# RMS-norm and transpose per 128-token block, placed after each block's residual, in an encoder-layer kernel on eight cores

## The chip, the cores and the metric

The kernel runs on all eight cores of one Trainium2 chip as one program. Each core works on its own data and no core exchanges data with another. The metric is device time in microseconds (us) of the slowest core.

## What is computed

One encoder layer over x of shape (4, 4096, 1024): a half-step SwiGLU FFN, three parallel mixers on one normalised input, and a second half-step FFN. Each sub-layer has an RMS norm before it and one after it.

```python
def rmsnorm(x, g):
    return x * rsqrt(mean(x * x, -1) + EPS) * g
def swiglu(h, w_gate, w_up, w_down):
    return (silu(h @ w_gate) * (h @ w_up)) @ w_down

h = rmsnorm(x, ffn1_pre)
x = x + 0.5 * rmsnorm(swiglu(h, ffn1_w_gate, ffn1_w_up, ffn1_w_down), ffn1_post)
h = rmsnorm(x, mix_pre)
q, k, v, gu, gv, qm = split(h @ w_in)
# branch 1: attention over all 4096 tokens, 8 query and 2 key/value heads of 64
# branch 2: gelu(gu) times a 128-token spatial mix of rmsnorm(gelu(gv))
# branch 3: 4-head cross-attention into 256 memory tokens
merged = sum over the branches r of sigmoid(h @ w_branch_gate[r] + b[r]) * branch_r
x = x + rmsnorm(merged @ w_out, mix_post)
h = rmsnorm(x, ffn2_pre)
x = x + 0.5 * rmsnorm(swiglu(h, ffn2_w_gate, ffn2_w_up, ffn2_w_down), ffn2_post)
```

D_MODEL is 1024, D_FF 2816. Two cores share one batch element: each does the first FFN and the keys and values for all 4096 tokens, and everything else for its own 2048 tokens.

## The kernel before

Tokens are worked on in tiles of 512, four blocks of 128. The program has two loops. Loop A runs over eight tiles: norm, first FFN (`ffn_tile`), norm again, keys and values. Loop B runs over the core's own four tiles: norm, the mixers, output projection, norm, second FFN.

**The order of work.** `Sched` holds one list of operations. Each says which engine runs it, what it reads and what it writes. Each engine takes its own operations in the order of that list, one behind the other, and waits on semaphores where an operand comes from another engine or a DMA. So the order in which the Python calls `S.add` is the order of each engine's queue. Weight loads are issued by POOL, loads of x, stores and rope tables by SP.

**The norm** (`norm_to_hT`, L217 to L242) takes four blocks at a time. ACT squares and sums each block (L220), then one square root for all four (L211), DVE takes the reciprocal (L214) and scales the four blocks into `htok` (L225). TensorE (PE) then transposes, for each of eight slices k of 128 channels, the four blocks into one PSUM buffer `pb` (L235), and DVE multiplies them by the gain into `hT[:, k]` (L239).

**The FFN** (`ffn_tile`, L260). Gate and up matmuls go over 11 weight slabs in three buffers `wsl` (L273), with SiLU on ACT (L278) and the product on DVE (L280). Then comes, for each block b, a down projection of 44 matmuls (L289) into one of the two `pb` buffers, and `post_norm_residual` (L246): ACT squares the PSUM result (L249), square root (L211), reciprocal (L214), scale by the gain (L254), add to x (L257). I call the four down projections dn(0) to dn(3).

**Around it.** In loop A the keys and values follow (L462 and L472, I call them KV) with `rope_norm`, and the next tile's first norm comes behind them. In loop B the output projection is L710, 16 matmuls for each block, each followed by `post_norm_residual`. The gate loop ahead of it (L665 to L701) has for each of 24 steps q 8 gate matmuls (L679) and 4 projection matmuls (L682), in two PSUM buffers `pa`. `ensure_loaded` (L396), called at the start of a tile, loads the blocks of x into a ring of six buffers `xr`.

Of the kernel before, what the change touches and what calls it, by code (L numbers as in the profile page):

```python
# [103 lines left out]
def build_program(stage="full"):  # L104
# [32 lines left out]
    with ExitStack() as es:  # L137
# [121 lines left out]

        def ffn_tile(which, xaps, xres, gp, gres):  # L260
            wgv, wuv = kview(wg[which]), kview(wu[which])
# [21 lines left out]
            for b in range(4):  # L283
                p = nxt("pb", 2)

                def dn(e, b=b, p=p):
                    for a in range(2):
                        for j in range(NJ):
                            i = e.matmul(pb[p][:, a, :], lhsT=AT[:, j, b * 128:(b + 1) * 128],  # L289
                                         rhs=wd[:, j, a * 512:(a + 1) * 512], start=(j == 0), stop=(j == NJ - 1))  # L290
                    return i
                S.add("pe", dn, reads=[f"at{j}" for j in range(NJ)] + ["wd"], writes=[f"pb{p}"])
                post_norm_residual(pb[p], f"pb{p}", xaps[b], xres[b], gp, gres)

        def load_wd(which):
# [109 lines left out]
        if stage == "full":  # L405
            for b in range(2):
                dma("sp", tbuf[b][:, :], mem[b * 128:(b + 1) * 128, :], [], [f"tbuf{b}"], f"tbuf{b}")
            norm_to_hT([tbuf[0][:, :], tbuf[1][:, :]], ["tbuf0", "tbuf1"], 24, nblk=2)
            s0 = load_slab(kview(w_mkv)[:, :, 0:512], lambda s: ws_slab[s])
# [29 lines left out]
        for ti, blks in enumerate(tilesA):  # L439
# [3 lines left out]
            xs = [xres(g) for g in blks]  # L443
            norm_to_hT(xa, xs, 0)
            ffn_tile(0, xa, xs, gpost[0], "gpost0")
            if own:
                for b in range(4):
                    r0 = ti * TT + b * 128
                    dst = x1s if stage == "full" else out
                    o = dma("sp", dst[r0:r0 + 128, :], xa[b], [xs[b]], [f"x1s{ti * 4 + b}", f"stq{b}"], f"x1st{b}")  # L450
                    store_ops.append(o)
            if stage != "full":
                continue
            norm_to_hT(xa, xs, 8)
            c = load_rope_tile(ti * TT)
# [29 lines left out]
        if stage == "full":  # L485
# [9 lines left out]
            for tb, blks in enumerate(tilesB):  # L495
# [3 lines left out]
                xs = [xres(g) for g in blks]  # L499
                norm_to_hT(xa, xs, 8)  # L500
                c = load_rope_tile(tb * TT)
# [163 lines left out]
                for cc in range(8):  # L665
                    for r in range(3):
# [4 lines left out]
                        if q % 8 == 0:  # L671
                            pslot = load_slab(w_pr.rearrange("(k p) n -> p k n", p=128)[:, :, (q // 8) * 1024:
                                                                                        (q // 8 + 1) * 1024],
                                              lambda s: ws_proj[s])
                        p = nxt("pa", 2)

                        def mmg(e, q=q, r=r, p=p, gslot=gslot, pslot=pslot):
                            for k in range(8):
                                e.matmul(pa[p][:, 0, :], lhsT=ws_slab[gslot][:, k, (q % 4) * 128:(q % 4 + 1) * 128],  # L679
                                         rhs=hT[:, k, :], start=(k == 0), stop=(k == 7))  # L680
                            for k in range(4):
                                i = e.matmul(pa[p][:, 1, :], lhsT=ws_proj[pslot][:, k, (q % 8) * 128:(q % 8 + 1) * 128],  # L682
                                             rhs=brT[r][:, k, :], start=(k == 0), stop=(k == 3))
                            return i
                        S.add("pe", mmg, reads=[f"ws{gslot}a", f"ws{pslot}a"] + HT_ALL + brres[r], writes=[f"pa{p}"])
                        g = nxt("sgi", 2)
                        S.add("act", lambda e, p=p, g=g, q=q: e.activation(out=sg[g][:, :], in_=pa[p][:, 0, :],  # L687
                                                                           func=AF.Tanh, bias=hb[:, q:q + 1], scale=0.5),
                              reads=[f"pa{p}", "hb"], writes=[f"sg{g}"])
                        dst = macc if r == 0 else mtmp  # L690
                        dres = "mx0" if r == 0 else "mx1"
                        S.add("dve", lambda e, p=p, g=g, dst=dst: e.scalar_tensor_tensor(  # L692
                            out=dst, in0=sg[g][:, :], scalar=1.0, in1=pa[p][:, 1, :], op0=ALU.add, op1=ALU.mult),
                            reads=[f"sg{g}", f"pa{p}"], writes=[dres])
                        if r == 1:
# [8 lines left out]
                for b in range(4):  # L704
# [10 lines left out]
                    post_norm_residual(pb[p], f"pb{p}", xa[b], xs[b], gpost[1], "gpost1")  # L715
                norm_to_hT(xa, xs, 16)
                ffn_tile(1, xa, xs, gpost[0], "gpost0")
                for b in range(4):
                    r0 = tb * TT + b * 128
                    o = dma("sp", out[r0:r0 + 128, :], xa[b], [xs[b]], [f"out{tb * 4 + b}", f"osq{b}"], f"ost{b}")  # L720
                    store_ops.append(o)

        S.finalize()
# [120 lines left out]
```

How the kernel before makes its waits and increments, by code:

```python
    def emit(self, eng_name, eng, esems, dsems, final_wait=()):  # L75
        ops = self.ops
        known = {}
        def wait_for(d):
            dop = ops[d]
            if dop["dma_key"] is not None:
                sem, val, key = dsems[dop["dma_key"]], dop["dma_val"], ("d", dop["dma_key"])
            else:
                sem, val, key = esems[dop["eng"]], dop["semval"], ("e", dop["eng"])
            if known.get(key, 0) >= val:
                return
            eng.wait_ge(sem, val)
            known[key] = val
        for op in ops:
            if op["eng"] != eng_name:
                continue
            for d in sorted(op["need"]):
                wait_for(d)
            ins = op["fn"](eng)
            if op["dma_key"] is not None:
                ins.then_inc(dsems[op["dma_key"]], 16)
            elif op["signal"]:
                ins.then_inc(esems[eng_name], 1)
        for d in final_wait:
            wait_for(d)
```

## Time and profile before

| what | value |
|---|---|
| median of 2 runs | 3487.63 us (3484.58 to 3490.67) |
| the profiled execution's own time | 3491.06 us |
| its span (core 1, the slowest) | 3489.5 us |
| spans of all cores | 3470.3 to 3489.5 us |
| PE busy (matmul) | 2659.8 us, 76% |
| ACT / DVE / POOL busy | 1106.6 / 1006.2 / 300.8 us |
| mean granted TensorE clock | 0.886 |

All eight cores do the same amount of work and end within 20 us of each other, so one core's trace stands for all. PE is the busiest engine by far, and the idle time on PE is what can be won or added. The granted clock is a share of TensorE's full speed. Its records take two values, 1.00 (2.4 GHz) and 0.50 (1.2 GHz).

How the rows of windows read: the stretch in us from the span's start, its length, then busy us (and instructions) of PE, PE's weight loads, DVE, ACT and POOL, then the mean granted clock, the DMA engines' busy share and GB/s. In a timeline a row has start, duration, engine, line, operation, what is written and read, and in brackets the idle time before it with what ended it.

### The profile page before, as it was taken

The numbers are of one execution on the slowest core, as the hardware profiler recorded it, in microseconds if no ns is written. First come the engines' busy times: TensorE is split into PE (matmuls) and PEld (weight loads), VectorE is DVE, ScalarE is ACT, GpSimd is POOL, SyncE is SP. The second block draws the span as 40 slices with busy tenths as digits, with TensorE's granted clock in tenths as the row PEclk, the third lists the DMA queues.
The fourth block names the chain that finished last, engine by engine and source line by source line (L and its number), as shares of the span: only waits on it lengthen the run. The fifth ranks groups of instructions, "written<-read, shape, count | busy, mean of one in ns | idle before, by whom it ended". The sixth has DMA issues, their size and how long they took to land.

```text
span 3489.5 us, 34714 instructions; the slowest of 8 cores (3470.3 to 3489.5 us)
## 1 busy us (share of the span) xinstructions
PE 2659.8 (76%) x11832; PEld 1123.0 (32%) x11832; DVE 1006.2 (29%) x1319; ACT 1106.6 (32%) x1518; POOL 300.8 (9%) x353
## 2 busy tenths in 40 slices
PE   1979797878879795687778687778687778587778
PEld 1434343333334342222333222333222333222333
DVE  2131313232232313413322513322512322512332
ACT  0121212211121211386121386121386121386121
POOL 1201011110101010000010000010000010000010
PEclk7989898989889897799889799889799889799889
DMA  9939496886859395500587300587310577310574
GB/s 166 144 78 133 89 123 98 110 120 92 100 84 116 67 109 112 90 10 7 87 102 130 53 15 7 85 101 124 59 18 7 85 98 116 58 19 7 85 94 76
DMA packets 369882, 285.53 MB, mean 82 GB/s; under 512 B 7728, under 2 KB 341680, under 8 KB 369712
## 3 DMA queue, kind: packets, MB, share of 16 engines
q0 software_dynamic: 351216, 227.69, 50.6%
q1 hardware_dynamic: 18496, 55.62, 4.9%
q8 instruction: 101, 1.65, 0.2%
q14 instruction: 69, 0.57, 0.1%
HBM read 489.98 MB, written 16.78 MB: 145 GB/s over the span
## 4 chain that ended last, share of the span: by engine, by line
PE 53%; DMA 16%; ACT 12%; DVE 9%; issue 8%; another core or an unknown queue 1%; POOL 0%; DVEq 0%; ACTq 0%; SPq 0%; POOLq 0%
PE pa L273 18%; PE pb L289 13%; DMA wsl<-wu 10%; ACT mx L594 8%; PE pa L679 5%; PE pb L602 3%; PE pa L682 2%; DMA wsl<-w_pr 2%; PE pa L590 2%; PE pb L603 2%; PE pa L588 2%; PE pb L710 2%; DVE htok L225 1%; PE pb L235 1%
## 5 line engine op out<-in xcount | busy, mean ns | idle before, releaser
L273 PE MATMUL pa<-hT,wsl 128*128 128x512 bf16 x4224 | 952.7, 388 | 75.8 <-DMA wsl<-wu 64.7
L273 PEld LDWEIGHTS pa<-hT,wsl 128*128 128x128 bf16 x4224 | 415.9, 99 | 609.9 <-issue 145.1
L594 ACT ACTIVATE mx<-pa 128x1024 bf16<-128x1024 f32 x512 | 501.4, 1022 | 101.4 <-PE pa L590 99.5
L289 PE MATMUL pb<-wd,AT 128*128 128x512 bf16 x2112 | 457.8, 379 | 19.6 <-DVE AT L280 19.6
L280 DVE TENSOR_TENSOR AT<-sg,pa 128x512 bf16<-128x512 f32 x264 | 181.5, 687 | 857.8 <-ACT sg L278 857.8
L278 ACT ACTIVATE sg<-pa 128x512 f32<-128x512 f32 x264 | 157.7, 597 | 742.9 <-PE pa L273 742.8
L235 PE MATMUL pb<-ident,htok 128*128 128x128 bf16 x784 | 100.5, 302 | 282.8 <-DVE htok L225 258.8
L289 PEld LDWEIGHTS pb<-wd,AT 128*128 128x128 bf16 x2112 | 205.8, 98 | 271.5 <-issue 25.2
L602 PE MATMUL pb<-mx,VA 128*128 128x512 bf16 x512 | 194.6, 380 | 103.4 <-ACT mx L594 102.0
L679 PE MATMUL pa<-hT,wsl 128*128 128x512 bf16 x768 | 202.1, 411 | 78.5 <-DMA wsl<-w_pr 77.8
L202 POOL DMA_DIRECT2D wsl<-wg x132 | 115.8, 877 | 1361.0 <-PE pa L273 812.9
L249 ACT ACTIVATE junk<-pb 128x1024 bf16<-128x1024 f32 x64 | 65.5, 1024 | 494.6 <-PE pb L289 404.1
L588 PE MATMUL pa<-AT,KT 128*128 128x512 bf16 x512 | 195.3, 381 | 1.6 <-ACT AT L579 1.6
L590 PE MATMUL pa<-vn,KT 128*128 128x512 bf16 x512 | 195.6, 382 | 0.0
L603 PE MATMUL pb<-mx,VB 128*128 128x512 bf16 x512 | 195.1, 381 | 0.0
L214 DVE RECIPROCAL rs<-sd 128x1 f32<-128x1 f32 (+2 forms) x105 | 17.4, 166 | 605.9 <-ACT sd L211 605.9
L235 PEld LDWEIGHTS pb<-ident,htok 128*128 128x128 bf16 x784 | 70.0, 129 | 315.9 <-issue 310.2
L616 DVE COPY tbuf<-pb 128x1024 f32<-128x1024 f32 x16 | 19.6, 1225 | 503.2 <-PE pb L603 503.2
L687 ACT ACTIVATE sg<-pa,hb 128x512 f32<-128x512 f32 x96 | 66.0, 687 | 300.8 <-PE pa L682 293.4
L602 PEld LDWEIGHTS pb<-mx,VA 128*128 128x128 bf16 x512 | 49.1, 96 | 319.1 <-issue 319.1
L679 PEld LDWEIGHTS pa<-hT,wsl 128*128 128x128 bf16 x768 | 79.1, 104 | 187.9 <-issue 112.0
L692 DVE SCALAR_TENSOR_TENSOR mx<-sg,pa 128x512 f32<-128x512 f32 x96 | 65.9, 687 | 224.3 <-ACT sg L687 224.3
(116 smaller groups left out, 2079.1 us busy)
## 6 DMA issues: line engine op xcount, KB each, us to landing
wsl<-wg POOLq DMA_DIRECT2D x132, 512.0 KB, 10.2
wsl<-wu POOLq DMA_DIRECT2D x132, 512.0 KB, 12.5
wsl<-w_bg POOLq DMA_DIRECT2D x24, 1024.0 KB, 8.8
xr<-xin SPq DMA_DIRECT2D x32, 512.0 KB, 7.3
wsl<-w_pr POOLq DMA_DIRECT2D x12, 1024.0 KB, 9.2
wd<-wd POOLq DMA_DIRECT2D x4, 2816.0 KB, 28.0
wsl<-w_kkv POOLq DMA_DIRECT2D x8, 1024.0 KB, 14.0
x1s<-xr SPq DMA_DIRECT2D x16, 512.0 KB, 2.7
```

Source lines behind the costliest of these rows:

```text
L202: return S.add(q, lambda e: e.dma_start(out=out_ap, in_=in_ap), reads=reads, writes=writes, dma_key=key)
L235: i = e.transpose(out=pt[:, b * 128:(b + 1) * 128], in_=htok[:, b, k * 128:(k + 1) * 128], identity=ident[:, :])
L273: i = e.matmul(pa[p][:, a, :], lhsT=ws_gu[s][:, a, k, c * 128:(c + 1) * 128], rhs=hT[:, k, :], start=(k == 0), stop=(k == 7))
L278: S.add("act", lambda e, p=p, g=g: e.activation(out=sg[g][:, :], in_=pa[p][:, 0, :], func=AF.Silu), reads=[f"pa{p}"], writes=[f"sg{g}"])
L280: S.add("dve", lambda e, p=p, g=g, j=j: e.tensor_tensor(out=AT[:, j, :], in0=sg[g][:, :], in1=pa[p][:, 1, :], op=ALU.mult), reads=[f"sg{g} ...
L289: i = e.matmul(pb[p][:, a, :], lhsT=AT[:, j, b * 128:(b + 1) * 128], rhs=wd[:, j, a * 512:(a + 1) * 512], start=(j == 0), stop=(j == NJ - 1))
L588: e.matmul(pa[p][:, 0, :], lhsT=KT[:, kb * 128:(kb + 1) * 128], rhs=AT[:, hp, :], start=True, stop=True)
L590: return e.matmul(pa[p][:, 1, :], lhsT=KT[:, kb * 128:(kb + 1) * 128], rhs=vn[:, hp, :], start=True, stop=True)
L594: S.add("act", lambda e, p=p, pi=pi: e.activation(out=mx[:, pi, :], in_=pa[p][:, :, :].rearrange("p a n -> p (a n)"), func=AF.Exp, scale=S ...
L602: e.matmul(pb[po][:, 0, :], lhsT=VA[:, kb, :], rhs=mx[:, pi, 0:512], start=st_, stop=sp_)
L603: return e.matmul(pb[po][:, 1, :], lhsT=VB[:, kb, :], rhs=mx[:, pi, 512:1024], start=st_, stop=sp_)
L679: e.matmul(pa[p][:, 0, :], lhsT=ws_slab[gslot][:, k, (q % 4) * 128:(q % 4 + 1) * 128], rhs=hT[:, k, :], start=(k == 0), stop=(k == 7))
```

## The change

A new function `norm_block` does the norm, the transposes and the gain for one block of 128 tokens. It replaces `norm_to_hT` everywhere. `ffn_tile` takes a function `after_block` that it calls behind each block's residual. In loop A that function stores the block, runs `norm_block` for the keys' and values' norm and loads a later block of x (`refill`). In loop B's output projection `norm_block` is called in the loop over blocks, and the store and `refill` follow each block of the second FFN. The gate loop takes four PSUM buffers in turn and not two. The gain is now one DVE operation for a block (a tensor by tensor product with the gain broadcast along the tokens), where it was one for each k.

```diff
+        def norm_block(xap_b, xres_b, b, gcol0):
+            c = next_stat(1)
+            S.add("act", lambda e: e.activation(out=junk[:, :], in_=xap_b, func=AF.Square, scale=1.0 / 32.0,
+                                                accum_out=st[:, c:c + 1]),
+                  reads=[xres_b], writes=["junk", f"st{c}"])
+            rstd_cols(c, 1)
+            S.add("dve", lambda e: e.tensor_scalar(out=htok[:, b, :], in0=xap_b, scalar1=rs[:, c:c + 1],
+                                                   scalar2=None, op0=ALU.mult),
+                  reads=[xres_b, f"rs{c}"], writes=[f"htok{b}"])
+            p = nxt("pa", 2)
+            pt = pa[p][:, 0, :].bitcast(BF16)
+
+            def tr(e):
+                for k in range(8):
+                    i = e.transpose(out=pt[:, k * 128:(k + 1) * 128], in_=htok[:, b, k * 128:(k + 1) * 128],
+                                    identity=ident[:, :])
+                return i
+            S.add("pe", tr, reads=[f"htok{b}", "ident"], writes=[f"pa{p}"])
+            S.add("dve", lambda e: e.tensor_tensor(
+                out=hT[:, :, b * 128:(b + 1) * 128], in0=pt.rearrange("p (k n) -> p k n", k=8),
+                in1=cols[:, gcol0:gcol0 + 8].unsqueeze(2).to_broadcast([128, 8, 128]), op=ALU.mult),
+                reads=[f"pa{p}", "cols"], writes=HT_ALL)
...
-        def ffn_tile(which, xaps, xres, gp, gres):
+        def ffn_tile(which, xaps, xres, gp, gres, after_block=None):
...
                 post_norm_residual(pb[p], f"pb{p}", xaps[b], xres[b], gp, gres)
+                if after_block is not None:
+                    after_block(b)
...
+        def refill(ti, b):
+            tgt = (ti + 1, b + 2) if b < 2 else (ti + 2, b - 2)
+            if tgt[0] < len(all_tiles):
+                g = all_tiles[tgt[0]][tgt[1]]
+                if g not in loaded:
+                    load_block(g)
+                    loaded.add(g)
...
-            norm_to_hT(xa, xs, 0)
-            ffn_tile(0, xa, xs, gpost[0], "gpost0")
-            if own:
-                for b in range(4):
+            for b in range(4):
+                norm_block(xa[b], xs[b], b, 0)
+
+            def after_a(b, ti=ti, own=own, xa=xa, xs=xs):
+                if own:
...
+                if stage == "full":
+                    norm_block(xa[b], xs[b], b, 8)
+                refill(ti, b)
+            ffn_tile(0, xa, xs, gpost[0], "gpost0", after_block=after_a)
...
-            norm_to_hT(xa, xs, 8)
...
-                        p = nxt("pa", 2)
+                        pt4, pres = [(pa[0], "pa0"), (pa[1], "pa1"), (pb[0], "pb0"), (pb[1], "pb1")][q % 4]
...
                     post_norm_residual(pb[p], f"pb{p}", xa[b], xs[b], gpost[1], "gpost1")
-                norm_to_hT(xa, xs, 16)
-                ffn_tile(1, xa, xs, gpost[0], "gpost0")
-                for b in range(4):
+                    norm_block(xa[b], xs[b], b, 16)
+
+                def after_b(b, tb=tb, ti=ti, xa=xa, xs=xs):
...
+                    refill(ti, b)
+                ffn_tile(1, xa, xs, gpost[0], "gpost0", after_block=after_b)
```

**PE at the end of the FFN in loop A.** In the rows below a name left of the arrow is written, those on the right are read; buffer numbers are part of the names; xN is N instructions in a row. Before (L273 gate and up, L289 down, L235 transposes):

```order
L273 MATMUL pa1<-hT,wsl0 128x512 x16
L289 MATMUL pb0<-wd,AT 128x512 x44
L289 MATMUL pb1<-wd,AT 128x512 x44
L289 MATMUL pb0<-wd,AT 128x512 x44
L289 MATMUL pb1<-wd,AT 128x512 x44
L235 MATMUL pb0<-ident,htok 128x128 x4
L235 MATMUL pb1<-ident,htok 128x128 x4
```

In the changed kernel (L296 gate and up, L312 down, L260 transposes, L500 the keys):

```order
L296 MATMUL pa1<-hT,wsl0 128x512 x16
L312 MATMUL pb0<-wd,AT 128x512 x44
L260 MATMUL pa0<-ident,htok 128x128 x8
L312 MATMUL pb1<-wd,AT 128x512 x44
L260 MATMUL pa1<-ident,htok 128x128 x8
L312 MATMUL pb0<-wd,AT 128x512 x44
L260 MATMUL pa0<-ident,htok 128x128 x8
L312 MATMUL pb1<-wd,AT 128x512 x44
L260 MATMUL pa1<-ident,htok 128x128 x8
L500 MATMUL pa0<-hT,wsl1 128x512 x16
```

The 32 transposes stood behind all four down projections. Now each block's eight stand between its own down projection and the next one.

**PE at the output projection in loop B.** Before, L710 is the projection and L273 the second FFN's gate and up:

```order
L682 MATMUL pa<-AT,wsl 128x512 x4
L710 MATMUL pb<-wsl,AT 128x512 x64
L235 MATMUL pb<-ident,htok 128x128 x32
L273 MATMUL pa<-hT,wsl 128x512 x352
L289 MATMUL pb<-wd,AT 128x512 x176
```

In the changed kernel the projection is L750:

```order
L721 MATMUL pb1<-AT,wsl2 128x512 x4
L750 MATMUL pb0<-wsl1,AT 128x512 x8
L750 MATMUL pb0<-wsl2,AT 128x512 x8
L260 MATMUL pa0<-ident,htok 128x128 x8
L750 MATMUL pb1<-wsl1,AT 128x512 x8
L750 MATMUL pb1<-wsl2,AT 128x512 x8
L260 MATMUL pa1<-ident,htok 128x128 x8
L750 MATMUL pb0<-wsl1,AT 128x512 x8
```

The 64 projection matmuls in a row are now four groups of 16, each with its block's eight transposes behind it.

**DVE at the first norm of the next tile in loop A,** behind the keys' and values' last operations. Before:

```order
L476 CAST VA<-pb1 128x4x64
L480 CAST VB<-pb1 128x4x64
L214 RECIPROCAL rs<-sd 128x4
L225 TENSOR_SCALAR htok<-xr,rs 128x1024 x4
L239 TENSOR_SCALAR hT<-pb0,cols_sb 128x512
L239 TENSOR_SCALAR hT<-pb1,cols_sb 128x512
```

In the changed kernel (L252 scales the block, L264 applies the gain to the transposed block):

```order
L514 CAST VA<-pb1 128x4x64
L518 CAST VB<-pb1 128x4x64
L214 RECIPROCAL rs<-sd 128x1
L252 TENSOR_SCALAR htok<-xr,rs 128x1024
L264 TENSOR_TENSOR hT<-pa1,cols_sb 128x8x128
L214 RECIPROCAL rs<-sd 128x1
L252 TENSOR_SCALAR htok<-xr,rs 128x1024
L264 TENSOR_TENSOR hT<-pa0,cols_sb 128x8x128
```

The four scalings stood together ahead of the eight gain operations. Now each block's scaling stands behind the block before's gain operation, which reads what PE transposed.

## Rows read from the trace of the kernel before

**Rows 1.** Windows, loop A, third tile: down projections, gap behind, gap behind KV
```profile
493.71:531.86 38.15, 38.15 (x176) 17.15 (x176) 8.02 (x9) 5.24 (x10) 0.66 (x1) 1.00 0.41 80
531.86:547.53 15.67, 4.05 (x32) 2.89 (x33) 9.23 (x16) 6.01 (x12) 0.00 (x0) 0.57 0.57 180
...
555.93:570.80 14.87, 4.05 (x32) 2.91 (x33) 12.11 (x20) 3.66 (x7) 1.75 (x2) 0.57 0.58 71
```
**Rows 2.** Windows, loop B, third tile: output projection, gap, gap behind the second FFN
```profile
2802.17:2820.00 17.83, 16.69 (x64) 6.70 (x64) 6.89 (x9) 5.24 (x10) 0.00 (x0) 0.85 0.34 47
2820.00:2835.78 15.78, 4.05 (x33) 2.90 (x33) 10.28 (x17) 6.01 (x12) 3.51 (x4) 0.64 1.01 134
...
2957.14:2978.82 21.68, 4.33 (x33) 2.89 (x34) 9.41 (x16) 6.01 (x12) 0.00 (x0) 0.59 0.28 98
```
**Rows 3.** Waits of PE: line <- what ended the wait: us, times, longest
```profile
PE pb L235 <- DVE htok L225: 258.8, 25, 17.2
...
PE pa L679 <- DMA wsl<-w_pr: 77.8, 8, 10.1
...
PE pa L679 <- DVE mx L692: 0.6, 3, 0.2
```
**Rows 4.** Timeline, end of third FFN, loop A: start, us, engine, operation [idle before]
```profile
504.66 1.28 ACT L211 ACT_TABLE_LOAD   x1
505.95 0.20 ACT L211 ACTIVATE sd<-st 128x1 f32<-128x1 f32 x1
...
531.96 1.02 ACT L249 ACTIVATE junk<-pb 128x1024 bf16<-128x1024 f32 x1 [8.09 <-PE pb L289]
...
535.12 1.23 DVE L257 TENSOR_TENSOR xr<-xr,tbuf 128x1024 f32<-128x1024 f32 x1
```
**Rows 5.** Timeline, the norm behind it, up to the first KV matmul
```profile
536.98 1.06 ACT L220 ACTIVATE junk<-xr 128x1024 bf16<-128x1024 f32 x1
...
538.81 2.74 DVE L225 TENSOR_SCALAR htok<-xr,rs 128x1024 bf16<-128x1024 f32 x4
...
541.70 1.01 PE L235 MATMUL pb<-ident,htok 128*128 128x128 bf16 x8 [9.84 <-DVE htok L225]
...
542.39 0.91 DVE L239 TENSOR_SCALAR hT<-pb,cols_sb 128x512 bf16<-128x512 bf16 x2 [0.84 <-PE pb L235]
...
546.37 0.91 DVE L239 TENSOR_SCALAR hT<-pb,cols_sb 128x512 bf16<-128x512 bf16 x2 [0.41 <-PE pb L235]
...
547.53 5.39 PE L462 MATMUL pa<-hT,wsl 128*128 128x512 bf16 x16 [0.85 <-DVE hT L239]
```
**Rows 6.** Timeline, DVE at the first norm of the fourth tile
```profile
561.69 0.17 DVE L214 RECIPROCAL rs<-sd 128x4 f32<-128x4 f32 x1
561.97 2.74 DVE L225 TENSOR_SCALAR htok<-xr,rs 128x1024 bf16<-128x1024 f32 x4
```
**Rows 7.** Groups by line: busy us, mean ns of one, idle before
```profile
L257 DVE TENSOR_TENSOR xr<-xr,tbuf 128x1024 f32<-128x1024 f32 x64 | 78.4, 1225 | 6.7
...
L225 DVE TENSOR_SCALAR htok<-xr,rs 128x1024 bf16<-128x1024 f32 x96 | 65.8, 748 | 2.6
```
**Rows 8.** Timeline, PE resuming after a wait in loop B
```profile
3000.61 3.57 PE L532 MATMUL pa<-hT,wsl 128*128 128x512 bf16 x8 [8.71 <-DVE vn L522]
3003.97 0.63 PE L535 MATMUL pa<-wsT_sb,vn 128*128 128x128 bf16 x4
```
**Rows 9.** Windows: an idle PE, then two stretches right behind idle times
```profile
1464.41:1469.28 4.87, 0.00 (x1) 0.03 (x1) 4.62 (x4) 0.64 (x2) 0.00 (x0) 0.50 1.17 213
1469.29:1472.77 3.48, 3.48 (x9) 1.28 (x10) 2.02 (x3) 0.00 (x0) 0.00 (x0) 0.50 0.44 82
...
2241.58:2247.59 6.01, 6.01 (x15) 2.10 (x16) 0.00 (x0) 0.64 (x1) 0.00 (x0) 0.50 0.88 147
```
**Rows 10.** Timeline, ACT behind the first block of an output projection
```profile
2808.44 1.02 ACT L249 ACTIVATE junk<-pb 128x1024 bf16<-128x1024 f32 x1 [16.47 <-PE pb L710]
```
**Rows 11.** Timeline, the first matmul of loop B's first tile
```profile
1401.78 4.94 PE L509 MATMUL pb<-wsl,hT 128*128 128x512 bf16 x16 [22.98 <-DMA wsl<-w_gv]
```

More of the change, by code:

```diff
@@ L407, in build_program @@
                 dma("sp", tbuf[b][:, :], mem[b * 128:(b + 1) * 128, :], [], [f"tbuf{b}"], f"tbuf{b}")
-            norm_to_hT([tbuf[0][:, :], tbuf[1][:, :]], ["tbuf0", "tbuf1"], 24, nblk=2)
+            for b in range(2):
+                norm_block(tbuf[b][:, :], f"tbuf{b}", b, 24)
             s0 = load_slab(kview(w_mkv)[:, :, 0:512], lambda s: ws_slab[s])
@@ L499, in build_program @@
                 xs = [xres(g) for g in blks]
-                norm_to_hT(xa, xs, 8)
+                for b in range(4):
+                    norm_block(xa[b], xs[b], b, 8)
                 c = load_rope_tile(tb * TT)
@@ L674, in build_program, with mmg @@
                                               lambda s: ws_proj[s])
[L675 to L677 removed]
+                        pt4, pres = [(pa[0], "pa0"), (pa[1], "pa1"), (pb[0], "pb0"), (pb[1], "pb1")][q % 4]
+                        def mmg(e, q=q, r=r, pt4=pt4, gslot=gslot, pslot=pslot):
                             for k in range(8):
[L679 removed]
+                                e.matmul(pt4[:, 0, :], lhsT=ws_slab[gslot][:, k, (q % 4) * 128:(q % 4 + 1) * 128],
@@ L680, in mmg @@
                                          rhs=hT[:, k, :], start=(k == 0), stop=(k == 7))
                             for k in range(4):
-                                i = e.matmul(pa[p][:, 1, :], lhsT=ws_proj[pslot][:, k, (q % 8) * 128:(q % 8 + 1) * 128],
+                                i = e.matmul(pt4[:, 1, :], lhsT=ws_proj[pslot][:, k, (q % 8) * 128:(q % 8 + 1) * 128],
                                              rhs=brT[r][:, k, :], start=(k == 0), stop=(k == 3))
                             return i
-                        S.add("pe", mmg, reads=[f"ws{gslot}a", f"ws{pslot}a"] + HT_ALL + brres[r], writes=[f"pa{p}"])
+                        S.add("pe", mmg, reads=[f"ws{gslot}a", f"ws{pslot}a"] + HT_ALL + brres[r], writes=[pres])
@@ L686, in build_program @@
                         g = nxt("sgi", 2)
-                        S.add("act", lambda e, p=p, g=g, q=q: e.activation(out=sg[g][:, :], in_=pa[p][:, 0, :],
-                                                                           func=AF.Tanh, bias=hb[:, q:q + 1], scale=0.5),
-                              reads=[f"pa{p}", "hb"], writes=[f"sg{g}"])
+                        S.add("act", lambda e, pt4=pt4, g=g, q=q: e.activation(out=sg[g][:, :], in_=pt4[:, 0, :],
+                                                                               func=AF.Tanh, bias=hb[:, q:q + 1],
+                                                                               scale=0.5),
+                              reads=[pres, "hb"], writes=[f"sg{g}"])
@@ L690, in build_program @@
                         dst = macc if r == 0 else mtmp
                         dres = "mx0" if r == 0 else "mx1"
-                        S.add("dve", lambda e, p=p, g=g, dst=dst: e.scalar_tensor_tensor(
-                            out=dst, in0=sg[g][:, :], scalar=1.0, in1=pa[p][:, 1, :], op0=ALU.add, op1=ALU.mult),
-                            reads=[f"sg{g}", f"pa{p}"], writes=[dres])
+                        S.add("dve", lambda e, pt4=pt4, g=g, dst=dst: e.scalar_tensor_tensor(
+                            out=dst, in0=sg[g][:, :], scalar=1.0, in1=pt4[:, 1, :], op0=ALU.add, op1=ALU.mult),
+                            reads=[f"sg{g}", pres], writes=[dres])
```

## The prediction

> **What bounds the kernel now.** I read the spans of the cores first (one program, equal spans), then the waits of PE, then windows over one tile of each loop, then the timeline inside the gaps. PE is the engine that is waited for. Within the down projections it runs without a pause at the full clock: 176 matmuls of 128x512 in 38.15 us, 0.217 us each, 9.5 us for a block [rows 1]. Its largest wait is for `htok`, 258.8 us over 25 norms [rows 3]. In loop A each tile has two such gaps. Between dn(3) and KV lie 15.7 us, between KV and the next gate and up 14.9 us [rows 1]. In loop B there are 15.8 us between output projection and second FFN, and 21.7 us behind the second FFN [rows 2]. These four gaps are what the change aims at. What it puts in their place is decided by the order on PE, shown above: the transposes of block b now stand ahead of the down projection of block b+1, and they need the end of a chain that only begins when dn(b) has ended.
>
> **The stall at each block.** I follow that chain from the end of dn(b), with the durations of today's last block. ACT starts on the PSUM result 0.10 us after the last down matmul (531.86 to 531.96). The residual is added 4.39 us after that start (531.96 to 535.12 plus 1.23) [rows 4]. Handing on to ACT takes some 0.1. From the start of the square over x to the start of the scaling it takes 1.83 us (536.98 to 538.81), a scaling 0.75, and PE starts 0.15 after its end (541.55 to 541.70) [rows 5, 7]. That sums to 7.3 us from the end of dn(b) to the first transpose of block b. Before, only the last block paid this, because dn(b+1) ran beside the chain of block b. Behind the waiting transposes in PE's queue stand the 44 matmuls of dn(b+1). ACT and DVE have nothing else then, they wait for dn(b+1) in turn.
>
> The first block pays more: the square root needs another table than SiLU or tanh, and the load takes 1.28 us [rows 4]. Today dn(1) hides it. The Trainium skill, page "ScalarE: Activation LUTs", section "What ACT_TABLE_LOAD costs", puts a switch at 2.66 us, the load and a drain of 1.38. Here the root starts 0.01 us behind the load's end (505.94 to 505.95) [rows 4], so I count 1.3; by the page the twelve exposed loads would add another 16 us, and the sum below would come to 3840.
>
> **The clock.** Behind its longer waits PE resumes at the lower level. A wait of 4.87 us lay wholly at a granted clock of 0.50 (1.2 GHz), to which it had fallen before, and the clock stayed there for 3.48 us of the work behind it; behind a longer wait it stayed for 6.01 us [rows 9]. At that level eight 128x512 matmuls took 3.36 us (3000.61 to 3003.97), 0.42 each, against 0.217 [rows 1, 8]. No row shows a wait of 7.3 us, only shorter and longer ones. I take the middle of the two, 4.8 us at the low level after each stall. Eight transposes of 128 columns cost a quarter of eight 0.42's, 0.9 us (the row of eight shows 1.01 with its tail [rows 5]). The other 3.9 us hold 9.3 matmuls that each take 0.2 longer: dn(b+1) takes 11.4 us and not 9.5.
>
> **Loop A, end of the FFN.** dn(0) 9.5; stall 7.3 + 1.3 + 0.9 = 9.5; dn(1) 11.4; stall 8.2; dn(2) 11.4; stall 8.2; dn(3) 11.4. Then the last block: 7.3 to the transposes, 1.1 to the gain operation (today 0.69 for four transposes [rows 5], four more add 0.43), 1.2 for that operation, 0.25 to PE (547.28 to 547.53 [rows 5]), 9.9 in all. No row shows this operation, a product of a bf16 PSUM block with a broadcast. The nearest are a tensor by tensor add of 1024 columns, 1.225 us [rows 7], and two 512-column gain operations of today, 0.91 [rows 5]; I take the first, which has the same operation and length. Sum 79.5 us, against 38.15 + 15.67 = 53.8 before: +25.7. This holds for seven tiles, **+180**. In the eighth, what follows dn(3) is hidden: PE sits idle 22.98 us for `w_gv` [rows 11], which is queued behind the reload of `wd`, and that waits for dn(3). Only the stalls between blocks count there: 9.5 + 9.5 + 3 x 11.4 + 2 x 8.2 = 69.6 against 38.2, **+31**.
>
> **The first norm of the next tile.** Here x is there already and the chain on ACT runs ahead. But DVE takes scaling and gain by turns now, and each gain operation waits for PE. For one block: 0.28 from reciprocal to scaling [rows 6], 0.75, 0.15, 1.1, 1.2, so 3.5 us, and four times that is 14.0 plus 0.25 to PE. Before, from the same reciprocal (561.69) to the first gate matmul (570.80) it took 9.1 us [rows 1, 6]. +5.1, seven times: **+36**. The first tile's waits for weights anyway.
>
> **Behind the second FFN** the same norm follows dn(3) with 4.5 us of residual, 14.0 and 0.25: 18.7 us against 21.7 [rows 2, 4]. `refill` brings the blocks earlier, so today's wait for them is gone. -2.9, three times: **-9**.
>
> **Output projection.** A block's 16 matmuls take 9.3 x 0.42 + 6.7 x 0.217 = 5.4 us behind a stall; the first takes 6.2 as today (2802.17 to 2808.44 less 0.1 [rows 2, 10]). 6.2 + 9.5 + 5.4 + 8.2 + 5.4 + 8.2 + 5.4 + 9.9 = 58.2 against 17.83 + 15.78 = 33.6. +24.6, four times: **+98**.
>
> **At nothing.** Four PSUM buffers in the gate loop: PE waited there 0.6 us for DVE, and 77.8 for `w_pr` [rows 3], which more PSUM does not bring. The stores and loads on SP are as many as before, 512 KB each; in loop A the loads now stand between the stores and ahead of the rope table, all inside the longer tail. POOL's queue is unchanged; its slabs get more time, not less.
>
> **Sum.** 180 + 31 + 36 - 9 + 98 = +336. The profiled execution took 3491 us, so 3827; it lies 3.4 above the median, so **3824 us**, 9.6% slower.
>
> **Rivals.**
> - *The clock stays at full speed.* A stall then costs 2.3 less (1.9 and half of the transposes), 36 times: 3740. Against it, the wait of 8.71 us and the shorter one of 4.87 both ended at the low level [rows 8, 9].
> - *The clock stays low through the whole down projection*, since PE now works and waits by turns. dn(b) 18.5 and not 11.4, 24 times, and 6.7 against 5.4, 12 times: +186, 4010. Against it, unbroken work brought the full clock back within 6.01 us [rows 9], and a down projection is unbroken for longer.
> - *Not slower: PE goes past the waiting transposes* and takes dn(b+1) first. Then only the last block's chain shows: 9.9 for 15.7 in seven tiles (-41) and for 15.8 four times (-24), with +36 and -9 as above: 3450, within 2%. It is decided by whether dn(1) begins within 0.2 us of dn(0)'s end. Against it: PE idled in 25 norms ahead of waiting transposes [rows 3], though nothing but work that depends on them stood behind. The Trainium skill, page "TensorE: Matmul & The Clock Gate", section "Step-by-step: what each phase is for", says that weight loads alone are pulled ahead and matmuls stay in program order; no row here shows it with independent work behind.
> - That the change does not do what it says, overlap the next stage with the FFN's tail, is the forecast itself.
>
> **How the numbers follow.** The forecast 0.88, clock full 0.04, clock low throughout 0.03, PE goes past 0.03, something else 0.02. Bounds of the forecast: gain operation 0.91 for 1.2, 51 exposed times, -16; low clock 3.48 or 6.01 us for 4.8, 36 times, -23 or +21; transposes 1.01 for 0.86, 76 times, +11; and 0.1 us an engine handover seven times in each of 36 stalls, +-25, an allowance of mine. Together 3760 to 3881. I widen that by some ten us on both sides, to **3750 to 3895**, for DMA waits in gate and up that I can't place. Two per cent is about what a measurement of this kernel tells from no change. Faster by more than that 0.01, within it 0.04, slower 0.95.
>
> **What would show it.** The timeline of the FFN's end in loop A must show 7 to 7.6 us of idle PE ahead of L260 behind each L312 group, 8.3 to 9 for the first, released by L252. The granted clock must be 0.50 for 3.5 to 6 us behind it. From dn(0) to KV some 79 us, from KV's end to gate and up some 20. L264 near 1.2 us. The wait of L260 for L252 should be the largest on PE, over 400 us. If dn(1) follows dn(0) at once, the forecast is wrong at its root; if L264 or the clock differ, only the size is.

## The result and the profile after

The changed kernel takes **3820.4 us**, median (12 runs), against 3496.1 us for the kernel before on the same chips (10 runs; 3487.6 in the runs shown ahead). The ratio is **1.0936**, with a 95% interval of 1.0916 to 1.0955: 9.4% slower, some 326 us. In some executions of any kernel here the cores of one die show a lower granted clock and take longer: the two medians are over all executions, while the ratios and rows in this document are from executions or dies without that.

The page of the changed kernel: span, busy time by engine, and PE's busy tenths and granted clock in 40 slices.

```profile
span 3818.8 us, 34413 instructions; the slowest of 8 cores (3780.8 to 3818.8 us)
...
PE 2692.6 (71%) x11603; PEld 1145.9 (30%) x11832; DVE 1051.6 (28%) x1290; ACT 1118.1 (29%) x1591; POOL 301.1 (8%) x353
...
PE   2858585858585858548766868658778659677758
...
PEclk7969797979797979769988989879899879899879
```

PE's busy share went from 76% to 71%. The slices alternate 8 and 5 through loop A: 8 is gate and up, 5 the end of the FFN with what follows it. The waits of PE (line <- what ended the wait: us, times, longest) name the place:

```profile
PE pa L260 <- DVE htok L252: 549.8, 98, 15.3
```

The same wait was 258.8 us in 25 norms [rows 3]. So PE waits some 290 us more for the normed blocks, in four times as many pieces. The span grew by 329.3 us (3489.5 to 3818.8). The third FFN's end in loop A, on PE's timeline (start, us, engine, operation, [idle before]):

```profile
556.84 9.66 PE L312 MATMUL pb<-wd,AT 128*128 128x512 bf16 x44 [1.63 <-DVE AT L303]
575.07 1.01 PE L260 MATMUL pa<-ident,htok 128*128 128x128 bf16 x8 [8.58 <-DVE htok L252]
...
576.31 10.18 PE L312 MATMUL pb<-wd,AT 128*128 128x512 bf16 x43 [0.22 <-issue]
593.78 1.01 PE L260 MATMUL pa<-ident,htok 128*128 128x128 bf16 x8 [7.30 <-DVE htok L252]
595.01 11.05 PE L312 MATMUL pb<-wd,AT 128*128 128x512 bf16 x43 [0.22 <-issue]
613.36 1.01 PE L260 MATMUL pa<-ident,htok 128*128 128x128 bf16 x8 [7.29 <-DVE htok L252]
614.59 11.50 PE L312 MATMUL pb<-wd,AT 128*128 128x512 bf16 x43 [0.22 <-issue]
633.38 1.01 PE L260 MATMUL pa<-ident,htok 128*128 128x128 bf16 x8 [7.29 <-DVE htok L252]
636.37 4.82 PE L500 MATMUL pa<-hT,wsl 128*128 128x512 bf16 x15 [1.97 <-DVE hT L264]
```

These are the rows that answer to [rows 1]: 176 down matmuls without a pause, then one gap of 15.7 us. Now PE stands still behind every block, 8.6 us and then 7.3 us three times, and dn(b+1) takes longer than the 9.66 us of dn(0). The rows of x43 and x15 lack the record of their first matmul (44 and 16 are issued), which is what the 0.22 us of "issue" stand for: these groups begin some 0.4 us before the start that is shown (experiment four's trace has them), so dn(1) to dn(3) take 10.6 to 11.9 us. What PE waits for is the chain of one block. Here is the one behind dn(1), on ACT and DVE, up to the gain operation:

```profile
586.58 1.02 ACT L272 ACTIVATE junk<-pb 128x1024 bf16<-128x1024 f32 x1 [12.78 <-PE pb L312]
...
588.36 1.28 DVE L277 SCALAR_TENSOR_TENSOR tbuf<-pb,rs,gpost 128x1024 f32<-128x1024 f32 x1
589.75 1.23 DVE L280 TENSOR_TENSOR xr<-xr,tbuf 128x1024 f32<-128x1024 f32 x1
591.07 1.06 ACT L248 ACTIVATE junk<-xr 128x1024 bf16<-128x1024 f32 x1 [3.08 <-DVE xr L280]
...
592.88 0.75 DVE L252 TENSOR_SCALAR htok<-xr,rs 128x1024 bf16<-128x1024 f32 x1
...
594.90 1.23 DVE L264 TENSOR_TENSOR hT<-pa,cols_sb 128x1024 bf16<-128x1024 bf16 x1 [1.26 <-PE pa L260]
```

Nine steps in a row on two engines (the roots and reciprocals are left out above) lead to the end of the scaling, and ACT too was idle for 12.78 us before them. No engine is the bound here, each waits for the next. The stages, from the starts of their first matmuls on PE in the two traces:

| stage | before, us | after, us | times | sum, us | predicted |
|---|---|---|---|---|---|
| loop A, dn(0) to KV | 53.8 | 80.2 (79.5 to 81.3) | 7 | +185 | +180 |
| eighth tile, dn(0) to loop B | 101.0 | 132.8 | 1 | +32 | +31 |
| next tile's first norm, from KV's last matmuls to gate and up | 16.8 | 22.2 | 7 | +37 | +36 |
| loop B, dn(0) to the next tile | 59.8 | 56.7 | 3 | -9 | -9 |
| output projection to gate and up | 33.6 | 58 | 4 | +98 | +98 |
| the keys' stage | | 0.9 shorter | 7 | -6 | 0 |
| gate and up, all twelve | 1001.3 | 995.4 | 1 | -6 | 0 |

The sum is +331, and the spans differ by 329. The missing first matmuls move up to 0.4 us from one stage to the next, without touching the sum. In traces that have them, dn(0) to KV takes 80.0 us in the mean (experiment four) and the first norm 21.8 (experiment six), +183 and +35. The two rows forecast at 0 are taken up below.

### The profile page after: what moved, and what is told of

Read it like the earlier page. It is cut to its first block, busy times and chain, and to the rows that moved or that the text cites. A ratio compares the mean times of both kernels' runs of the same rounds, so it can differ in the third digit from the quotient of the medians.

```text
span 3818.8 us, 34413 instructions; the slowest of 8 cores (3780.8 to 3818.8 us)
## 1 busy us (share of the span) xinstructions
PE 2692.6 (71%) x11603; PEld 1145.9 (30%) x11832; DVE 1051.6 (28%) x1290; ACT 1118.1 (29%) x1591; POOL 301.1 (8%) x353
## 4 chain that ended last, share of the span: by engine, by line
PE 54%; ACT 13%; DMA 12%; DVE 11%; issue 8%; another core or an unknown queue 1%; POOL 0%; DVEq 0%; ACTq 0%; POOLq 0%; SPq 0%
PE pa L296 19%; PE pb L312 13%; ACT mx L633 7%; DMA wsl<-wu 7%; PE pa L718 3%; PE pb L641 3%; PE pa L260 2%; PE pb L750 2%; PE pb L718 2%; DMA wsl<-w_pr 2%; DVE htok L252 2%; DVE tbuf L277 2%; PE pa L629 2%; PE pb L642 2%; DVE xr L280 2%
## 5 line engine op out<-in xcount | busy, mean ns | idle before, releaser
L296 PE MATMUL pa<-hT,wsl 128*128 128x512 bf16 x4133 | 944.9, 388 | 83.9 <-DMA wsl<-wu 56.5
L296 PEld LDWEIGHTS pa<-hT,wsl 128*128 128x128 bf16 x4224 | 417.1, 100 | 609.0 <-issue 143.5
L312 PE MATMUL pb<-wd,AT 128*128 128x512 bf16 x2071 | 495.8, 402 | 26.4 <-DVE AT L303 20.4
L260 PE MATMUL pa<-ident,htok 128*128 128x128 bf16 x784 | 99.1, 306 | 549.8 <-DVE htok L252 549.8
L312 PEld LDWEIGHTS pb<-wd,AT 128*128 128x128 bf16 x2112 | 217.5, 104 | 300.4 <-issue 85.7
L214 DVE RECIPROCAL rs<-sd 128x1 f32<-128x1 f32 x178 | 28.6, 161 | 819.6 <-ACT sd L211 819.6
L260 PEld LDWEIGHTS pa<-ident,htok 128*128 128x128 bf16 x784 | 75.7, 137 | 583.9 <-issue 583.9
L718 PE MATMUL pa<-hT,wsl 128*128 128x512 bf16 x384 | 111.5, 443 | 79.7 <-DMA wsl<-w_pr 79.7
L264 DVE TENSOR_TENSOR hT<-pa,cols_sb 128x1024 bf16<-128x1024 bf16 x98 | 120.0, 1225 | 124.2 <-PE pa L260 124.2
L248 ACT ACTIVATE junk<-xr 128x1024 bf16<-128x1024 f32 x96 | 100.7, 1049 | 155.8 <-DVE xr L280 148.4
L750 PE MATMUL pb<-wsl,AT 128*128 128x512 bf16 x252 | 87.7, 524 | 44.1 <-DMA wsl<-w_out 43.2
## 6 DMA issues: line engine op xcount, KB each, us to landing
wsl<-wu POOLq DMA_DIRECT2D x132, 512.0 KB, 12.1
```

What stands on the lines that cost most here:

```text
L260: i = e.transpose(out=pt[:, k * 128:(k + 1) * 128], in_=htok[:, b, k * 128:(k + 1) * 128], identity=ident[:, :])
L296: i = e.matmul(pa[p][:, a, :], lhsT=ws_gu[s][:, a, k, c * 128:(c + 1) * 128], rhs=hT[:, k, :], start=(k == 0), stop=(k == 7))
L718: e.matmul(pt4[:, 0, :], lhsT=ws_slab[gslot][:, k, (q % 4) * 128:(q % 4 + 1) * 128], rhs=hT[:, k, :], start=(k == 0), stop=(k == 7))
L750: i = e.matmul(pb[p][:, a, :], lhsT=AT[:, k, b * 128:(b + 1) * 128], rhs=ws_slab[sl][:, k, :], start=(k == 0), stop=(k == 7))
```

## The experiments

Expectations were written before the runs and say "after" for the changed kernel. Ratios are against the kernel before.

**One: only the place in the queue.** The changed kernel, with the transposes and the gain of block b listed behind dn(b+1), or behind the next block's projection. Each operation is the same.

```diff
 def norm_block(..., gcol0, lag=False):
     ...                       # square, root, reciprocal, scaling: as before
+    if lag:
+        return
+    norm_tail(b, gcol0)       # the transposes and the gain operation
 ...
     S.add("pe", dn, ...)
+    if after_down is not None and b > 0:
+        after_down(b - 1)     # norm_tail(b - 1, 8)
     post_norm_residual(...)
```

> The changed kernel with one thing moved: the eight transposes and the gain operation of block b are listed one block later, behind the next block's down projection (or output projection). All instructions are the same, and ACT and DVE do the same work. Theory (the place in PE's queue costs the time): at the FFN's end in loop A the chain of 7.3 us, 8.6 for the first block, fits beside a down projection of 9.5 us. From dn(0) to KV it takes 38.2 + 2 x 0.5 + 10.3 = 49.4 us and not 80.2 (-30.8, seven tiles, and -30.5 in the eighth); at the output projection the 3.5 us of the next block cover only part of the chain, and from its start to gate and up it takes some 41.5 us and not 58.1 (-16.6, four times). Sum -312: 3500 us, within 1% of the kernel before. PE's wait for htok falls from 550 to about 260 us. Rival (norming by single blocks costs in itself, with its extra square roots, reciprocals and the 1.2 us gain operation, wherever the transposes stand): over 3700 us.

Measured: ratio 1.0024 (1.0003 to 1.0046). dn(0) to KV 49.0 us, output projection to gate and up 39.8 to 41.5 us. PE's timeline at a loop A tile's end, and PE's wait:

```profile
486.43 19.15 PE L317 MATMUL pb<-wd,AT 128*128 128x512 bf16 x88 [1.63 <-DVE AT L308]
505.42 0.61 PE L265 MATMUL pa<-ident,htok 128*128 128x128 bf16 x8
505.86 9.66 PE L317 MATMUL pb<-wd,AT 128*128 128x512 bf16 x44
...
532.84 1.01 PE L265 MATMUL pa<-ident,htok 128*128 128x128 bf16 x8 [6.93 <-DVE htok L252]
...
535.43 5.70 PE L509 MATMUL pa<-hT,wsl 128*128 128x512 bf16 x16 [1.58 <-DVE hT L269]
```
```profile
PE pa L265 <- DVE htok L252: 311.1, 74, 15.1
```

dn(0) and dn(1) are one run of 88 matmuls again, the transposes find `htok` ready, and only the last block's chain shows. Nothing was made cheaper and almost the whole loss is gone. So the loss is the order on PE, and working the norm by single blocks does not cost 300 us in itself. It is not free either. The ratio of 1.0024 is a balance: against the kernel before, seven FFN ends are 33 us shorter, as three blocks of four are now normed beside the down projections, and the second FFN's ends 9 us; the first norms in loop A are 35 us longer, and the output projections 29 us. The wait came out at 311 us where I expected some 260: I had undercounted the waits at the first norms, four for a tile.

**Two: the wait kept, the clock kept up.** The changed kernel, with unused matmuls of `wd` by itself listed ahead of each waiting group of transposes, into a PSUM bank that nobody reads there. They are added work that fills the wait.

```diff
+            if fill:                     # 36 for block 0, 30 for the others
+                def fl(e):
+                    for k in range(fill):
+                        i = e.matmul(pa[p][:, 1, :], lhsT=wd[:, k % 8, 0:128],
+                                     rhs=wd[:, k % 8, 512:1024], start=True, stop=True)
+                    return i
+                S.add("pe", fl, reads=["wd"], writes=[f"pa{p}"])
             S.add("pe", tr, reads=[f"htok{b}", "ident"], writes=[f"pa{p}"])
```

> The changed kernel with matmuls added that nothing uses: ahead of the waiting transposes PE does 30 matmuls of 128x512 (36 for the first block), some 6.5 us of work, into a PSUM bank that nobody reads. The chain on ACT and DVE is the same, so the transposes start as late as before, 7.3 us behind dn(b), but PE does not idle. Theory (part of the cost is the lower clock behind each stall): the granted clock stays 1.00 at the FFN's end, a down projection behind a stall takes 9.5 us and not about 10.9, a block's output projection 3.5 and not about 5.4; with the transposes and the keys at full speed that is -42 in loop A's FFN ends, -26 at the output projections, -20 in the keys and first gate matmuls behind: 3725 us. Rival (the waits alone cost, the clock next to nothing): 3800 to 3820 us. If the added matmuls themselves delay the transposes: over 3820.

Measured: ratio 1.0661 (1.0640 to 1.0682). PE's timeline, and the window from dn(0) to KV (us, then busy us and instructions of PE, weight loads, DVE, ACT and POOL, mean granted clock, DMA share, GB/s):

```profile
550.23 9.66 PE L319 MATMUL pb<-wd,AT 128*128 128x512 bf16 x44
559.73 6.64 PE L260 MATMUL pa<-wd 128*128 128x512 bf16 x30
567.18 0.61 PE L267 MATMUL pa<-ident,htok 128*128 128x128 bf16 x8 [0.82 <-DVE htok L252]
567.62 9.66 PE L319 MATMUL pb<-wd,AT 128*128 128x512 bf16 x44
```
```profile
531.55:604.17 72.62, 67.77 (x334) 31.09 (x335) 19.25 (x24) 11.96 (x25) 0.67 (x1) 1.00 0.32 76
```

The next down projection takes 9.66 us, at a granted clock of 1.00, although the transposes ahead of it start no earlier by the chain. The ratio fell by 0.0275, some 96 us. Not all of that is the low clock's part in the loss, for the kernel before pays the low clock behind its last block too. From the stage starts, 59 us were won at the FFN's ends in loop A (640.5 us over eight tiles in experiment four, which has the same FFN ends and a complete trace, to 581.6) and 27 at the output projections (232.5 to 205.1). What else was won lies mostly in the stages behind them, which were as slow in the kernel before. So some 86 us of the 326 are the low clock's at most. I had expected 42 us and not 59 at the FFN's ends: I had put the down projections at 10.9 us, and in experiment four's trace they take 11.6 in the mean. The other 240 us or so stay although PE hardly stands still there: the chain is as long as before, and the unused work only fills it. To win them back, the wait has to go.

**Three to six: each part alone on the kernel before.** First `norm_block` at the output projection only:

```diff
                     post_norm_residual(pb[p], f"pb{p}", xa[b], xs[b], gpost[1], "gpost1")
-                norm_to_hT(xa, xs, 16)
+                    norm_block(xa[b], xs[b], b, 16)
```

> The kernel before with one part of the change alone: at the output projection in loop B the norm, transposes and gain follow each block's residual; all else as before, two PSUM buffers in the gate loop too. Theory: +24.6 us in each of four tiles, +98: 3584 us. The rival that takes stalls as hidden elsewhere (weights for gate and up come late anyhow) gives less than +50.

Measured: ratio 1.0274 (1.0259 to 1.0289), +95 us. PE's timeline, from the projection to gate and up 57.57 us:

```profile
2839.64 5.95 PE L733 MATMUL pb<-wsl,AT 128*128 128x512 bf16 x16 [10.98 <-DMA wsl<-w_out]
...
2894.50 1.01 PE L260 MATMUL pa<-ident,htok 128*128 128x128 bf16 x8 [7.29 <-DVE htok L252]
2897.21 63.16 PE L296 MATMUL pa<-hT,wsl 128*128 128x512 bf16 x280 [1.70 <-DVE hT L264]
```

Then inside the FFN of loop A only:

```diff
-            ffn_tile(0, xa, xs, gpost[0], "gpost0")
+            ffn_tile(0, xa, xs, gpost[0], "gpost0",
+                     after_block=lambda b, xa=xa, xs=xs: norm_block(xa[b], xs[b], b, 8))
...
-            norm_to_hT(xa, xs, 8)
```

> The kernel before with one part of the change alone: in loop A the norm, transposes and gain follow each block's residual inside the FFN's tail. Everything else, the first norms, the output projection, the loads of x, is as before. Theory: +26.4 us in seven tiles and some +31.5 in the eighth, as in the changed kernel's trace, so +216: 3695 us on a chip where the kernel before takes 3478. Rival (the parts help one another, so that one alone costs much less or much more): off by over 40 us.

Measured: ratio 1.0619 (1.0568 to 1.0670), +215 us; dn(0) to KV 79.3 to 81.2 us.

`refill` behind the second FFN's blocks only (with the stores there):

```diff
+                def after_b(b, tb=tb, ti=ti, xa=xa, xs=xs):
                     ...
                     store_ops.append(o)
+                    refill(ti, b)
+                ffn_tile(1, xa, xs, gpost[0], "gpost0", after_block=after_b)
```

> The kernel before with one part of the change alone: in loop B the store and the next loads of x follow each block of the second FFN. Theory: the 5.6 us for which ACT waits for x behind the second FFN go away, and the gap behind it falls from 21.7 to 15.7 us, the length of the same norm in loop A: -6.0 us, three times, -18: 3460 us on a chip where the kernel before takes 3478. Rival (the load was hidden anyway): no difference.

Measured: ratio 0.9944 (0.9921 to 0.9966), so 19.5 us faster (12 to 27): under 1%, but clear of no change, and the stage shows it. dn(0) to the next tile takes 53.8 us, 59.8 before. PE's timeline there:

```profile
2944.31 1.01 PE L235 MATMUL pb<-ident,htok 128*128 128x128 bf16 x8 [9.84 <-DVE htok L225]
...
2950.50 5.29 PE L519 MATMUL pb<-wsl,hT 128*128 128x512 bf16 x16 [0.85 <-DVE hT L239]
```

The gap is 9.84 and 6.19, so 16.0 us; it was 21.7 [rows 2]. The blocks of x are there in time. The same `refill`, with `norm_block` for the first norms of both loops:

```diff
-            norm_to_hT(xa, xs, 0)
+            for b in range(4):
+                norm_block(xa[b], xs[b], b, 0)
...
-                norm_to_hT(xa, xs, 8)
+                for b in range(4):
+                    norm_block(xa[b], xs[b], b, 8)
```

> The kernel before with the loads of x as in the changed kernel, and with its norm by blocks at the first norm of each tile alone, where no down projection is at stake: DVE takes scaling and gain by turns. Theory: in loop A 5.3 us more between the keys' and values' last matmul and gate and up, seven times, +37, and behind the second FFN 3 us less than before, three times, -9: +28, 3506 us on a chip where the kernel before takes 3478. Against the run with the loads alone that is +46. Rival (the norm by blocks costs nothing where the order on PE is the same): as the run with the loads alone, some 3460.

Measured: ratio 1.0052 (1.0022 to 1.0082), +18 us (8 to 29), where I expected 28. From KV's last matmuls to gate and up 21.8 us (before 16.8), dn(0) to the next tile in loop B 56.6 us. The stages are as expected; the total is too small a difference to tell 18 from 28.

**Seven: four PSUM buffers in the gate loop only.**

```diff
-                        p = nxt("pa", 2)
+                        pt4, pres = [(pa[0], "pa0"), (pa[1], "pa1"), (pb[0], "pb0"), (pb[1], "pb1")][q % 4]
```

> The kernel before with one part of the change alone: the gate loop takes four PSUM buffers in turn and not two. Theory: PE waits there for weights and not for PSUM (0.6 us in all), so no difference, within 2 us of the kernel before. Rival (PSUM limits the gate loop): up to -20 us.

The first run gave a single time, 3476.76 us, and no ratio. A second one followed:

> The kernel before with four PSUM buffers in the gate loop alone, again, since that run gave one undisturbed time alone, 3477 us. Theory: no difference, within 5 us of the kernel before. Rival (PSUM limits the gate loop): up to -20 us.

Measured: ratio 1.0011 (0.9995 to 1.0026), no difference. PE's wait there is what it was, to the tenth [rows 3]:

```profile
PE pa L679 <- DMA wsl<-w_pr: 77.8, 8, 10.3
```

The parts add up: 215 + 95 + 18 + 0 = 328 us against some 326 for the whole. The intervals are 18 us either way for the first part and 10 for the third, so it is luck that the sums agree within 2 us.

**Eight: the norm's steps spread over their neighbours.** On the kernel before: in loop A the squares and the scaling of a block follow its residual, and its transposes stand behind the next down projection, its gain operation behind that block's residual. The next tile's first norm is listed ahead of the keys' last operations (`rope_norm`, whose DVE operations are reordered for it). At the output projection all transposes stand behind the last block's matmuls. In loop B the next tile's norm is done within the second FFN's end. `refill` is in. The core of the edit:

```diff
                 S.add("pe", dn, ...)
+                behind = after_down(b) if after_down is not None else None
                 post_norm_residual(pb[p], f"pb{p}", xaps[b], xres[b], gp, gres)
+                if behind is not None:
+                    behind()
+                if after_block is not None:
+                    after_block(b)
...
+            def down_a(b):
+                if b == 0:
+                    return None
+                t_ = norm_tr(b - 1)
+                return lambda: norm_gain(b - 1, 8, t_)
...
+                norm_to_hT(nxa, nxs, 0, part=2)
+            rope_norm(pa[pk], f"pa{pk}", 58, 59, cs[c], f"cs{c}", KT[:, ti * TT:(ti + 1) * TT], f"KT{ti}")
```

> The kernel before with the norm's steps spread so that no engine waits for a chain that begins on it: in loop A's FFN tail the transposes of block b come behind dn(b+1); the next tile's scalings run while PE does the keys, and its transposes and gains go ahead of the keys' rotary step on DVE; at the output projection the chain of block b comes behind the next block's residual and all transposes behind the last projection; in loop B the next tile's norm runs inside the second FFN's tail. Theory: FFN end in loop A -5 us in seven tiles, keys and values to gate and up -9 in seven, output projection -4 in four, behind the second FFN -17 in three: -166, some 3310 to 3345 us on a chip where the kernel before takes 3478, with 0 to 30 us given back to waits for weights in gate and up. Rival (gate and up is paced by its weight loads, 1.03 of the DMA engines' time in today's windows, so that a shorter gap only moves PE's idle time there): -60 or less, 3420 or more.

The first run gave a single time, 3285.26 us, and no ratio. A second one followed:

> The same kernel as the run with the norm's steps spread over the neighbours, again, since that run gave one undisturbed time alone, 3285 us. Theory (the gaps are gone, gate and up is not slowed): 3280 to 3290 us again, -5.5% against the kernel before. Rival (that one time was an outlier): 3340 or more.

Measured: ratio **0.9448** (0.9398 to 0.9498), 5.5% faster than the kernel before. PE's timeline (a core with a span of 3286.2 us), third tile of loop A, and PE's two waits for the normed blocks:

```profile
477.38 9.66 PE L324 MATMUL pb<-wd,AT 128*128 128x512 bf16 x43
...
504.28 1.01 PE L268 MATMUL pa<-ident,htok 128*128 128x128 bf16 x8 [6.85 <-DVE htok L258]
507.26 4.74 PE L524 MATMUL pa<-hT,wsl 128*128 128x512 bf16 x15 [1.97 <-DVE hT L276]
...
518.16 0.38 PE L241 MATMUL pb<-ident,htok 128*128 128x128 bf16 x4 [0.35 <-DVE hT L245]
519.50 40.78 PE L308 MATMUL pa<-hT,wsl 128*128 128x512 bf16 x183 [0.95 <-DVE hT L245]
```
```profile
PE pa L268 <- DVE htok L258: 76.4, 16, 7.2
...
PE pb L241 <- DVE htok L227: 38.3, 3, 17.6
```

Together that is 114.7 us, where it was 258.8 [rows 3]. From PE's stage starts, summed over the run: KV to gate and up (23.7 to 13.0 us, seven times) -74.5; dn(0) to the next tile in loop B (59.8 to 42.7, three times) -51.1; dn(0) to KV (53.8 to 49.3, seven times) -31.4; gate and up, twelve of them, -25.6; from loop B's first matmul to gate and up (382.8 to 377.9, four times) -19.7, most of it behind the output projection; the start -2.0 and the eighth tile +1.1. That is -203.2, and the spans differ by 203.3. The ratio makes it some 192 us. The trace of the kernel before is of one of its longer executions, and its gate and up stages, 1001.3 us, are the longest in any trace here (976 to 995 in the others), so little of their -25.6 can be put down to this version. This trace too lacks first matmuls (x43, x15), which again moves up to 0.4 us between stages. My first expectation, -166 with up to 30 given back, was too cautious: KV to gate and up gave more than the 63 I had put there, and gate and up gave nothing back. My rival, that shorter gaps would only lengthen the slab-fed gate and up stage, did not come true: it takes 79.5 to 83.5 us, before 81.8 to 86.2.

## Why the prediction was right

- **The order on PE decides.** This was the root of it, and the rival that PE goes past waiting transposes would have given 3450. In the changed kernel's timeline dn(1) depends on nothing that is late, yet it starts only behind the transposes that waited 8.58 us (575.07 and 576.31). That agrees with the Trainium skill, page "TensorE: Matmul & The Clock Gate", section "Step-by-step: what each phase is for": matmuls stay in program order. Experiment one is the proof from the other side, with the same operations and the ratio down from 1.0936 to 1.0024.
- **The stall of 7.3 us** came out at 7.29 to 7.31 in 22 of the 24 stalls between blocks without a table load; two at the output projection took 7.55 and 7.66. It was a sum of today's last block's rows, which is the same chain with the same neighbours.
- **The first block's 1.3 us more** for the table load came out at 1.28 (8.58 against 7.30). The further 1.38 us of drain that the Trainium skill's page "ScalarE: Activation LUTs", section "What ACT_TABLE_LOAD costs", adds does not show here; by it, an estimate, the first stall would have been 9.96.
- **The gain operation,** for which no row stood, was taken as 1.2 us from an addition of the same length. It is 1225 ns:

```profile
L264 DVE TENSOR_TENSOR hT<-pa,cols_sb 128x1024 bf16<-128x1024 bf16 x98 | 120.0, 1225 | 124.2 <-PE pa L260 124.2
```

- **The clock** was the least certain term: 4.8 us at the low level behind each stall, the middle of two rows. The records show 2.72 to 6.01 us, mean 4.68, behind 24 stalls in the FFN, and 4.05 to 4.57, mean 4.34, behind 12 at the output projection. The mean held; single stalls did not. My marker of 3.5 to 6 us failed at the first stall shown above. There the low level ended 2.72 us after the transposes began, within dn(1): from its first record to 580.00 the mean is 0.80. Behind the next stall it lasted until 598.27:

```profile
576.31:580.00 3.69, 3.69 (x14) 1.57 (x14) 1.11 (x1) 0.00 (x0) 0.00 (x0) 0.80 0.33 130
...
595.01:598.27 3.26, 3.26 (x8) 1.18 (x8) 1.11 (x1) 0.00 (x0) 0.00 (x0) 0.50 0.49 161
598.27:606.07 7.80, 7.80 (x36) 3.33 (x34) 0.00 (x0) 0.00 (x0) 0.00 (x0) 1.00 0.00 0
```

  What this did to the down projections is read from experiment four, whose trace has all matmuls. In the same tile:

```profile
561.34 11.13 PE L312 MATMUL pb<-wd,AT 128*128 128x512 bf16 x44
...
580.58 11.74 PE L312 MATMUL pb<-wd,AT 128*128 128x512 bf16 x44
...
600.43 12.05 PE L312 MATMUL pb<-wd,AT 128*128 128x512 bf16 x44
619.79 1.01 PE L260 MATMUL pa<-ident,htok 128*128 128x128 bf16 x8 [7.31 <-DVE htok L252]
622.39 5.25 PE L487 MATMUL pa<-hT,wsl 128*128 128x512 bf16 x16 [1.58 <-DVE hT L264]
```

  So dn(1) to dn(3) took 11.1, 11.7 and 12.1 us, where 11.4 stood for each. Over the 24 in that trace they took 10.6 to 12.2, mean 11.6, with the low level lasting 2.74 to 6.02, mean 4.68. The transposes took 0.81 from their start to the next matmul (0.9 forecast), and the last part, from dn(3)'s end to KV, 9.9 as forecast. The misses of single stalls cancel, so the sum of 79.5 was hit more closely than its clock term deserves: that the middle of two rows lay near the mean of 24 is in part luck. Both clock rivals are refuted: behind each stall the clock was low, and in no down projection did it stay low to the end. Experiment two sizes the clock's part at 86 us at most; the prediction's rival at full clock had it at 84.
- **The other terms** are in the table above. The first norm's DVE that takes turns with PE shows in the same tile: four groups of L260, 3.42 us apart (predicted 3.5), and 20.3 us from KV's end to gate and up.

```profile
642.24 1.95 PE L510 MATMUL pb<-wsl,hT 128*128 128x128 bf16 x32
...
651.11 1.01 PE L260 MATMUL pa<-ident,htok 128*128 128x128 bf16 x8 [6.92 <-DVE htok L252]
654.53 1.01 PE L260 MATMUL pa<-ident,htok 128*128 128x128 bf16 x8 [2.41 <-DVE htok L252]
...
664.45 51.02 PE L296 MATMUL pa<-hT,wsl 128*128 128x512 bf16 x219 [2.07 <-DVE hT L264]
```

- **Not foreseen:** the keys' stage and gate and up became shorter, by 6 us each. For gate and up that is within its spread: where it is listed as before, in experiment seven, the twelve took 993.4 us. Of the keys' 6 us some 3 are the missing first matmuls. The stage is also shorter with the part in loop A alone, where none is missing (49.9 us over eight tiles, 55.0 before); why is open.
- **At nothing:** four PSUM buffers, shown by experiment seven. The stores and loads of x within loop A's FFN had no run of their own; with the norm alone moved, its end took 79.3 to 81.2 us, and with them 79.5 to 81.3.

## What to carry to other kernels

An engine that takes its instructions in order waits at the first one that is not ready, so the place of a dependent step in the list counts as much as its cost: put it behind as much independent work as its chain is long. Here a chain of 7.3 us fits beside a down projection of 9.5 us, and not beside a projection of 3.5 us, where it has to lag further or go behind the last block. To say what moving a step will do, walk the chain from the producer's end to the consumer's start in the rows of today, and look at what stands behind the consumer in its engine's queue.

## What was not expected of the hardware

- The time at the lower clock level behind 24 almost equal stalls (7.3 and 8.6 us) varied between 2.72 and 6.01 us. Why, no run here tells.
- A DMA share over 1 does not mean that the stage is held up by its transfers. In the fourth tile of loop A, gate and up has 1.06 in the kernel before and 1.15 in the version of experiment eight. There it takes 80.3 us and not 83.2, with PE busy for 76.6 (seven of its 352 matmuls have no record), and PE waits for slabs for 1.6 us in it, before 2.4:

```profile
570.80:653.95 83.15, 79.02 (x352) 34.47 (x353) 15.12 (x22) 14.42 (x23) 17.69 (x21) 0.97 1.06 122
```
```profile
519.50:599.79 80.29, 76.56 (x345) 33.98 (x353) 20.66 (x27) 14.65 (x24) 17.72 (x21) 1.00 1.15 138
```
